# Each pair of row gathers waits for the landing of the last pair of its kind

## The diff under test

GpSimd gets more waits; nothing is computed or moved otherwise. From group 2 of u and in the loop, pair m of u is issued when pair m-1 of u has landed, and pair m of v when pair m-1 of v has landed (for m = 0 it is pair 7 of the group before). In group 1 of u pair m waits for pair m-2. The gathers of group 0 and the last 32 gathers, which are v alone, have no new wait. In the loop the counts to wait for are held in registers, which go up by 32 for each group. So at most one pair of u and one of v are under way.

```diff
@@ -2777,16 +2777,23 @@
                 first_v(m)
             pool.wait_ge(experts_ready, 2)
             for m in range(BATCHES):
+                if m > 1:
+                    pool.wait_ge(u_in[m - 2], 2 * PAIR_IN)
                 fetch_u(1, m, BATCHES + m + 1)
             for m in (2, 4):
                 first_v(m)
             pool.wait_ge(experts_ready, 3)
             for m in range(BATCHES):
+                pool.wait_ge(u_in[m - 1], (3 if m else 2) * PAIR_IN)
                 fetch_u(2, m, 2 * BATCHES + m + 1)
                 if m in (0, 2, 4):
                     first_v(5 + m // 2)
             group_count = pool.alloc_register("group_count")
             v_group_count = pool.alloc_register("v_group_count")
+            landed = [[pool.alloc_register(f"{x}_landed_{k}") for k in ("before", "now")] for x in "uv"]
+            for regs, groups in zip(landed, (3, 1)):
+                for k in range(2):
+                    pool.reg_mov(regs[k], (groups + k) * PAIR_IN)
             pool.reg_mov(group_count, 4)
             pool.reg_mov(v_group_count, 2)
             pool.reg_mov(u_count, 3 * BATCHES + 1)
@@ -2798,13 +2805,20 @@
                     pool.wait_ge(experts_ready, group_count)
                     pool.reg_add(group_count, group_count, 1)
                     for m in range(BATCHES):
+                        pool.wait_ge(v_in[m - 1], landed[1][m > 0])
                         next_v((1 + i) % 3, m)
+                        pool.wait_ge(u_in[m - 1], landed[0][m > 0])
                         next_u(i % 3, m)
+                    for regs in landed:
+                        for reg in regs:
+                            pool.reg_add(reg, reg, PAIR_IN)
             g = TT * NH - 1
             pool.wait_ge(v_named, g - 1)
             pool.wait_ge(experts_ready, g + 1)
             for m in range(BATCHES):
+                pool.wait_ge(v_in[m - 1], (g - 1 if m else g - 2) * PAIR_IN)
                 fetch_v((g - 2) % 3, m, (g - 3) * BATCHES + m + 1)
+                pool.wait_ge(u_in[m - 1], (g + 1 if m else g) * PAIR_IN)
                 fetch_u(g % 3, m, g * BATCHES + m + 1)
             pool.wait_ge(v_named, g)
             for m in range(BATCHES):
```

## What the kernel has to compute

```python
def chunk(xc):                       # 128 tokens; there are two chunks
    q = (xc @ peer_wq).reshape(128, 8, 256)
    s1 = jnp.einsum('chd,nd->chn', q[..., :128], peer_keys[0])
    s2 = jnp.einsum('chd,nd->chn', q[..., 128:], peer_keys[1])
    v1, i1 = lax.top_k(s1, 16)
    v2, i2 = lax.top_k(s2, 16)
    ...
    top_s, pos = lax.top_k(cand_s, 16)
    e = jnp.take_along_axis(cand_i, pos, axis=-1)
    g = jax.nn.softmax(top_s, axis=-1)
    u = peer_u[e]
    h = jax.nn.gelu(jnp.einsum('cd,chkd->chk', xc, u))
    return jnp.einsum('chk,chkd->cd', g * h, peer_v[e])
```

## The kernel as it stood

| | |
|---|---|
| time, median of 3 runs | 1266.06 us (1262.0 to 1267.53) |
| the profiled execution's own time | 1264.14 us |
| its span in the profile | 1261.5 us |
| busy: PE, DVE, ACT, POOL | 1039.0, 774.9, 411.5, 883.6 us |
| gathers: queue of GpSimd | 268.47 MB, 55.3% of the DMA engines' span |
| DMA over the whole span | 283 GB/s |
| DMA from 700 to 1200 us | 367 GB/s, of it 94.5% by the gathers' queue |
| issue of one gather of v, of u (POOL, L2727) | 956 ns, 953 ns |

### One profiled run, no edit

The page is one execution under the profiler, slowest core; times in us unless marked ns, Lnnn a source line. Parts: engine busy times, 40 slices in busy tenths (PEclk is TensorE's granted clock), DMA queues, the critical chain, the costliest instruction groups (busy, mean ns, idle before and its releaser), DMA issues.

```text
span 1261.5 us, 13029 instructions
## 1 busy us (share of the span) xinstructions
PE 1039.0 (82%) x4236; PEld 674.7 (53%) x4236; DVE 774.9 (61%) x1708; ACT 411.5 (33%) x764; POOL 883.6 (70%) x827
## 2 busy tenths in 40 slices
PE   7999999999999989768895785866948768668586
PEld 6889788888888967757332331322313323223132
DVE  4467344576797786558875674765736736647346
ACT  5456656444437563113122121121201211203051
POOL 6866487999996893554765766767657657676664
PEclk9999999999999999878996986967879779788799
DMA  7633245554554427887999999989899999898987
GB/s 272 200 134 139 97 162 181 191 191 178 198 202 166 158 111 265 290 328 260 367 355 351 399 345 360 391 334 411 334 386 363 341 367 375 334 411 346 390 327 305
DMA packets 89727, 356.80 MB, mean 283 GB/s; under 512 B 9680, under 2 KB 9808, under 8 KB 82384
## 3 DMA queue, kind: packets, MB, share of 16 engines
q0 software_dynamic: 73728, 268.47, 55.3%
q1 hardware_dynamic: 15520, 86.15, 19.4%
q10 hardware_dynamic: 432, 1.57, 0.3%
HBM read 355.10 MB, written 1.05 MB: 282 GB/s over the span
## 4 chain that ended last, share of the span: by engine, by line
DVE 25%; issue 23%; PE 23%; POOL 16%; another core or an unknown queue 9%; DMA 2%; ACT 1%; DVEq 0%; POOLq 0%; SPq 0%; ACTq 0%
DVE u_row L2510 13%; POOL w_lo L2678 11%; PE bank L903 6%; PE bank L905 3%; POOL u_row L2727 3%; PE bank L1359 3%; POOL v_row L2727 2%; PE bank L738 2%; PE bank L740 2%; PE bank L739 2%; PE bank L1278 1%; PE bank L1233 1%; DVE full L2485 1%; DVE s_idx L2461 1%
## 5 line engine op out<-in xcount | busy, mean ns | idle before, releaser
L1359 PE MATMUL bank<-v_row,diag 128*128 128x512 f32 x928 | 466.0, 651 | 167.6 <-issue 138.5
L1359 PEld LDWEIGHTS bank<-v_row,diag 128*128 128x128 f32 x928 | 189.0, 206 | 443.6 <-issue 410.2
L2678 POOL TENSOR_TENSOR w_lo<-raw,w_hi 128x512 fp32r<-128x512 f32 (+1 forms) x280 | 367.1, 1348 | 81.3 <-ACT w_hi L1498 81.2
L2727 POOL DMA_INDIRECT v_row<-peer_v_dram,expert_of_v x240 | 229.5, 956 | 159.8 <-remote 74.5
L2510 DVE CUSTOM_DVE_ANT_0 u_row<-u_row,bank 128x1024 f32<-128x1024 f32 x256 | 302.4, 1216 | 53.9 <-issue 42.6
L2727 POOL DMA_INDIRECT u_row<-peer_u_dram,expert x256 | 243.9, 953 | 116.0 <-issue 70.8
L1793 ACT ACTIVATE diag<-consts,mixw 128x128 f32<-128x128 f32 x256 | 78.9, 388 | 507.8 <-remote 409.2
L1498 ACT ACTIVATE w_hi<-raw 128x2048 fp32r<-128x2048 f32 x71 | 135.7, 1912 | 73.4 <-PE bank L740 29.0
L903 PE MATMUL bank<-hT_high_and_low,w_hi 128*128 128x512 f32 x352 | 124.3, 398 | 0.2
L905 PE MATMUL bank<-hT_high_and_low,w_lo 128*128 128x256 f32 x352 | 98.5, 280 | 0.0
L903 PEld LDWEIGHTS bank<-hT_high_and_low,w_hi 128*128 128x128 f32 x352 | 66.1, 188 | 17.0 <-POOL w_lo L2678 1.5
(11 more groups left out here) (300 smaller groups left out, 1471.5 us busy)
## 6 DMA issues: line engine op xcount, KB each, us to landing
raw<-stream_dram SPq DMA_DIRECT2D x74, 1024.0 KB, 4.9
u_row<-peer_u_dram,expert POOLq DMA_INDIRECT x256
v_row<-peer_v_dram,expert_of_v POOLq DMA_INDIRECT x240
raw_late<-stream_dram SPq DMA_DIRECT2D x3, 1024.0 KB, 4.9
raw_late<-stream_dram SPq DMA_DIRECT2D x4, 512.0 KB, 5.7
residual<-x_in_dram SPq DMA_DIRECT2D x2, 512.0 KB, 4.8
out_dram<-residual SPq DMA_DIRECT2D x4, 256.0 KB, 2.2
consts<-consts_in_dram SPq DMA_DIRECT2D x1, 840.0 KB, 12.1
```

The lines of the kernel that those rows point to most:

```text
L1359: ins = mm(accs[half][:, :], diag[:, 2 * m + i, :], row[:, half * 512:(half + 1) * 512], start=False, stop=True, skip_group_check=True)
L2678: ins = nc.gpsimd.tensor_tensor(w_lo[r][:, cols], source[:, cols], w_hi[r][:, cols].bitcast(F32), ALU.subtract)
L2727: nc.gpsimd.indirect_dma_start(rows[2 * m + i][:, :], None, table_in, bass.IndirectOffsetOnAxis(ap=named[:, b, 2 * m + i:2 * m + i + 1], a ...
```

## A guess before measuring

The prediction took the gathers to bound the kernel, at 46 us a group. 13 groups, each 8.4 us longer, give 109 us, and group 2 some 10 us more: about 1385 us, range 1290 to 1460 us.

## Timing with the edit

New time over old: 1.1397, so slower.

The changed kernel takes 1441.96 us (median of 10 runs), the kernel before on the same chips 1265.27 us: the ratio is 1.1397 (95% interval 1.137 to 1.1424). The change costs 177 us. One of the ten runs, at 1622.42 us with a granted TensorE clock of 0.64 against 0.90 in the others, is a slow run; it is left out of the ratio and hardly moves the median.

What follows compares the result with a forecast made beforehand.

Steps and rivals of the forecast that it cites:

- the round trip of a pair: With one pair of each kind under way, each moves one pair in 6.5 to 7.45 us; GpSimd needs 5.0 for both.
- eight pairs at 6.8 us are 54.4 us a group: In groups 3 to 15, a pair of each kind per 6.8 us makes a group 8.4 us longer than 46 us.
- the two bounds: Time per pair: 6.5 us for one issued after an idle stretch, 7.45 us for one behind other gathers.
- The sum: Groups 3 to 15, 13 groups each 8.4 us longer, give 109 us.
- The delay ahead of the loop: Group 2, with u nearly alone, adds some 10 us more.
- the stalls go: GpSimd's 6 us stall in each group of 46 us goes, since the engines keep up at the lower rate.
- The way to the other side: If pairs land within 5.1 us, transfers stay full, groups take 41 us, 13 save 65: about 1200 us; chance of faster 0.10.

## Afterwards

### Why the prediction was right in direction and range, and low in size

**Main cause.** The change makes GpSimd wait for a landing between two pairs of the same kind, and the round of issue, landing and restart takes 7.4 us, while GpSimd without that wait issues a pair of v and a pair of u in 5.0 us. With one pair of each kind under way the rate is therefore 284 GB/s in place of 367, a group takes 59 us in place of 46, and the kernel 1441.96 us in place of 1265.27. With as many waits and register additions, but each for the pair two back, the kernel took 1255.64 us against 1260.3 us before: the extra instructions by themselves cost nothing while GpSimd runs ahead, and the depth of one pair is what costs. With v alone waiting for its last pair, and u not, it took 1446.86 us: one such chain sets the pace for both, as GpSimd issues them in turns.

**That the round trip of a pair is longer than GpSimd's issuing** was right. The prediction read 6.5 us from a pair that was issued after an idle stretch, and 7.45 us from the last gathers of the kernel before, of which the trace has a full landing for the very last alone. The landing measured within the changed kernel is 6.4 to 6.9 us from a pair's first issue (1.25 us to the second gather, then 5.1 to 5.6 us).

On the price of one transfer the Trainium skill ("DMA: Bandwidth & Descriptors", section "Anatomy of one DMA — SWDGE (gpsimd) path") gives 2.0 us and the bytes over 436e3 per us for a DMA issued by GpSimd. For one gather that is an estimate of 3.2 us; the trace does not agree: it shows 5.1 to 5.6 us from the start of the issue to the landing, with up to four gathers under way, and the measurement decides. In group 2 of the changed kernel a pair of u ran with nothing else of the gathers beside it, and its second gather, issued at 610.81 us, took 5.3 us too (the next pair was issued at 616.41, 0.26 us after the landing). By the estimate a pair would have landed 4.45 us after its first issue, below the 5.0 us, and no slowdown would have been forecast from it.

**The term that was mis-sized: "eight pairs at 6.8 us are 54.4 us a group".** The 6.8 us were a landing alone, near the middle of the two bounds, and the landing came out at 6.4 to 6.9. Left out was the time from the landing to the next issue: 0.75 us in the loop. With it the round is 7.4 us and the group 59 us. That this lies within the prediction's bound of 7.45 us is in part luck: that bound was a longer landing with no restart, and what was measured is a shorter landing with one. Writing the loop out, so that the waits are against constants, shortens that gap to 0.23 us, and the kernel took 1414.79 us: 25 us of the 177 hang on it, half of what the gap alone would give, since the landings became longer. Whether the gap lies in the register additions or in waits against registers was not separated.

**The sum.** For 13 groups the prediction had 109 us; in the trace these groups take 165.3 us longer. Its start was 46 us a group, which the trace bears out (from 609.77 to 1202.62 us are 592.9, or 45.6 a group); the error lies in the new group, 58.3 us on the average of the 13 where the prediction had 54.4.

**The delay ahead of the loop** was put at 10 us, for group 2; in the trace it is 11.9 us. That is close by luck: group 2 took 20.4 us longer, twice the forecast, and group 1, where a pair of u waits for the one two back, took 8.5 us less, which was not foreseen. With the waits of groups 1 and 2 alone the kernel took 8.5 us more than before, and its group 3 began 8.6 us later. The loop's waits without those ahead of it were not tried.

**That the stalls go** was right. GpSimd's waits for an unnamed releaser ("remote") from 700 to 1200 us were 65.7 us before; in the changed kernel there are none, and this is what it waits for:

```profile
POOL u_row L2727 <- DMA u_row<-peer_u_dram,expert: 117.5, 66, 2.6
POOL v_row L2727 <- DMA v_row<-peer_v_dram,expert_of_v: 73.4, 59, 2.5
```

The stalls were worth about 6 us a group (46 us against the 40 that GpSimd needs to issue 32 gathers), and the new waits cost 19 (59 against 40): that is why their end is no gain. **The way to the other side** (a pair lands within 5.1 us, the transfers stay full, about 1200 us) failed at its condition: the landings came 6.4 to 6.9 us after a pair's first issue.

### What to carry to other kernels

A bound on transfers under way has a price that can be read beforehand: bytes under the bound, divided by the whole round from the first issue to the next one, restart of the issuing engine included; if that is under the rate that the engine reaches by issuing freely, the bound is the new limit. Where one engine issues several streams in turns, the slowest bounded stream sets the pace of all. And an issue loop that hides its register work while it runs ahead shows it as soon as it has to wait for each result.

### What the runs showed of the hardware that was not expected

- From the end of a wait to the issue of a gather GpSimd needs 0.75 us in the changed kernel's loop, where a register addition stands between them, and 0.23 us with the loop written out, where the counts are constants. In the loop of the kernel before, the same additions did not show: a gather was issued every 1.25 us.
- Fewer gathers under way hardly make one land sooner: 5.1 to 5.6 us with four at most and 5.3 us with two, where the last gather of all, which no kernel bounds, took 6.2 us in the kernel before.
- While the transfers ran at 410 GB/s for long, TensorE and VectorE fell behind in the kernel before: 1.01 and 2.29 us busy in the 4 us from 936, against 4.00 each from 904. Five short instructions of VectorE start 1.4 us apart there (from 920.65 to 926.25 us), with no wait that the profile shows.
- In group 1 the kernel before issues 20 gathers in one stretch, and GpSimd then waits 16.9 us for VectorE. With at most two pairs of u under way the engines stay busy, and the group takes 33 us in place of 42. The same 4 us of the kernel before and of the changed kernel (busy us of TensorE, its weight load, VectorE, ScalarE and GpSimd; granted clock, DMA share, GB/s):

```profile
548.00:552.00 4.00, 1.06 (x2) 0.76 (x3) 0.04 (x2) 0.00 (x0) 3.09 (x4) 0.67 1.03 410
548.00:552.00 4.00, 4.00 (x24) 3.64 (x23) 3.90 (x15) 1.18 (x3) 2.08 (x3) 1.00 0.79 263
```

- At 284 GB/s the stalls of the loop are gone too, and with a bound of eight gathers (each pair waits for the one two back), where the mean rate is 367 GB/s as before, they remain (58.7 us in 500). What holds the engines back at the higher rate stays open.
